# Four transformer layers on one core: per-engine event lists for the heads of the third layer

### What does this kernel compute?

```python
def even_layer(x, norm, w_in, gq_a, gk_a, rpb, gq_b, gk_b, w_out, ang_row, ang_col):
    h = rmsnorm(x, norm)
    qa, ka, va, qb, kb, vb, gate = _split(h @ w_in, SPLIT_E)   # 512,512,512,512,128,128,1024
    qa, ka = rmsnorm(qa, gq_a), rmsnorm(ka, gk_a)              # per head of 64
    oa = neighbourhood_attention(qa, ka, va, rpb)              # 8 heads
    qb, kb = rmsnorm(qb, gq_b), rmsnorm(kb, gk_b)
    # rotate halves of qb, kb by the row and the column angle
    ob = attend_blocks(qb, kb, vb, D_HEAD ** -0.5)             # 8 heads, 2 key heads
    o = jnp.concatenate([oa, ob], -1) * jax.nn.silu(gate)
    return o @ w_out                                           # added to x
```

### What does the change do?

Layer 2 gets an event list for each of TensorE, ScalarE, VectorE and GpSimd. The first pairs of heads stand among the remaining units of the input projection and the gate chunks, and the four units of the first output chunk stand among the last pairs. The two gate chunks share one pair of PSUM banks and leave them as raw gates, two copies of 128x512 for each chunk, one on ScalarE and one on VectorE. One SiLU over all 128x2048 gates follows the last of them. The weighted sums of the neighbourhood pairs leave PSUM ungated by ScalarE copies (`OS`), and are multiplied by their gates later (`MP`). All transposed probabilities are copied by ScalarE, where the engines took turns before. The score buffers go from three PSUM banks to two, and the softmax factors are formed for a pair at once. The lists of ScalarE and VectorE are cut here to their beginning, the place of the SiLU and the first products, and their end.

```diff
...
-                  ("w_in_e_2", 5), ("gate_e", 4), ("w_out_e_2", 2), ("w_in_o_2", 3), ("w_cq_b_2", 2),
+                  ("w_in_e_2", 5), ("gate_e", 2), ("w_out_e_2", 2), ("w_in_o_2", 3), ("w_cq_b_2", 2),
...
-    BANK[DENSE[_name]], BANK[DENSE[_name] + 1] = (0, 2) if _name == "w_out_e_2" else (2, 0)
+    BANK[DENSE[_name]], BANK[DENSE[_name] + 1] = 2, 0
+BANK.update({DENSE["w_in_e_2"] + c: bank for c, bank in enumerate((0, 2, 0, 2, 2))})
...
+                      ("gate_o", (2, 2)), ("gate_e", (2, 2))]:
...
+PE_2 = [("unit", 1, 0), ("unit", 1, 1), ("unit", 1, 2), ("unit", 1, 3), ("unit", 2, 0), ("unit", 2, 1), ("prep", 0),
+        ("unit", 2, 2), ("unit", 2, 3), ("unit", 3, 0), ("unit", 3, 1), ("prep", 2), ("unit", 3, 2), ("S", 0),
+        ("prep", 3), ("unit", 3, 3), ("prep", 1), ("S", 1), ("unit", 4, 0), ("unit", 4, 1), ("T", 0, 0), ("T", 0, 1),
+        ("S", 2), ("unit", 5, 0), ("unit", 5, 1), ("unit", 5, 2), ("unit", 5, 3), ("T", 1, 0), ("prep", 6),
+        ("PV", 0), ("S", 3), ("unit", 6, 0), ("prep", 4), ("T", 1, 1), ("unit", 6, 1), ("T", 2, 0), ("S", 4),
+        ("T", 2, 1), ("unit", 6, 2), ("unit", 6, 3), ("prep", 5), ("S", 5), ("PV", 1), ("T", 3, 0), ("PV", 2),
+        ("T", 3, 1), ("S", 6), ("T", 4, 0), ("T", 4, 1), ("PV", 3), ("out", 0, 0), ("S", 7), ("T", 5, 0),
+        ("T", 5, 1), ("PV", 4), ("T", 6, 0), ("PV", 5), ("T", 6, 1), ("out", 0, 1), ("T", 7, 0), ("T", 7, 1),
+        ("PV", 6), ("PV", 7), ("out", 0, 2), ("out", 0, 3)]
...
+ACT_2 = [("hi", 2, 0), ("hi", 2, 1), ("take", 0), ("SQ", "qa"), ("hi", 2, 2), ("hi", 2, 3), ("hi", 3, 0),
...
+         ("E", 3, 1), ("C", 2, 0), ("hi", 7, 3), ("E", 4, 0), ("E", 4, 1), ("C", 2, 1), ("gt", 6, 0), ("SILU",),
+         ("E", 5, 0), ("E", 5, 1), ("OS", 1), ("C", 3, 0), ("C", 3, 1), ("MH", 0), ("MH", 1), ("OS", 2), ("E", 6, 0),
...
+         ("MH", 6), ("hi", 8, 0), ("MH", 7), ("hi", 8, 1), ("hi", 8, 2), ("hi", 8, 3)]
...
+DVE_2 = [("GT",), ("lo", 2, 0), ("take", 0), ("lo", 2, 1), ("RED", "qa"), ("lo", 2, 2), ("lo", 2, 3), ("take", 1),
...
+         ("lo", 6, 3), ("SC", 3, 0), ("X", 4, 1), ("SC", 3, 1), ("gt", 6, 1), ("lo", 7, 0), ("SC", 4, 0),
+         ("X", 5, 0), ("X", 5, 1), ("D", 5), ("SC", 4, 1), ("MP", 0), ("lo", 7, 1), ("SC", 5, 0), ("MP", 1),
+         ("X", 6, 0), ("ML", 0), ("ML", 1), ("X", 6, 1), ("SC", 5, 1), ("lo", 7, 2), ("SC", 6, 0), ("MP", 2),
...
+         ("lo", 8, 1), ("lo", 8, 2), ("lo", 8, 3)]
...
+POOL_2 = [("POW", "qa"), ("WIN", 0), ("WIN", 1), ("POW", "ka"), ("WIN", 2), ("WIN", 3), ("WIN", 4), ("WIN", 5),
+          ("WIN", 6), ("POW", "qb"), ("WIN", 7), ("POW", "kb")]
...
-    def score_bank(stage, i):
-
-        return i % 3 if stage == "attn2" else i % 2
+    def unit_2(c, k):
+
+        return FIRST["w_in_e_2", c] + k if c < 7 else FIRST["w_out_e_2", c - 7] + k
+
+    def product_of(stage, p):
+
+        k = p - PAIR0[stage]
+        if stage == "attn2" and k < 4:
+            return osum[:, k, :]
+        lo = 1024 if stage == "attn2" else 0
+        return tmp[:, lo + (p % 2) * T:lo + (p % 2) * T + T]
+
+    def score_bank(i):
+
+        return i % 2
...
-        power("qa", hrs[:, 0:16], hss[:, 0:16], 16)
-        pool.wait_ge(sem("bias_in"), n_bias)
-        window(0)
-        power("ka", hrs[:, 16:32], hss[:, 16:32], 16)
-        window(1)
-        window(2)
-        power("qb", hrs[:, 32:48], hss[:, 32:48], 16)
-        power("kb", hrs[:, 48:52], hss[:, 48:52], 4)
-        for h in range(3, 8):
-            window(h)
+        powers = {"qa": (0, 16), "ka": (16, 16), "qb": (32, 16), "kb": (48, 4)}
+        for what, at in POOL_2:
+            if what == "POW":
+                lo, w = powers[at]
+                power(at, hrs[:, lo:lo + w], hss[:, lo:lo + w], w)
+            else:
+                if at == 0:
+                    pool.wait_ge(sem("bias_in"), n_bias)
+                window(at)
...
+        def sum_out(k):
+
+            p = PAIR0["attn2"] + k
+            act.wait_ge(pv_done, INST0["attn2"] + 2 * k + 2)
+            act.wait_ge(t_filled, max(FILL["prep2", j] for j in range(4)) + 1)
+            n.activation(osum[:, k, :], ps[:, OB + p % 2, 0:T], ACT.Copy).then_inc(sem("sums_out"), 1)
...
+                elif what == "gt":
+                    act.wait_ge(units_used, LAST["w_in_e_2", at[0]])
+                    g = 4 * (at[0] - 5)
+                    n.activation(gT[:, g:g + 2, :].rearrange("p b t -> p (b t)"), ps[:, BANK[DENSE["gate_e"]], :],
+                                 ACT.Copy).then_inc(acc_free[0], 1)
+                elif what == "SILU":
+                    for t in range(NT):
+                        act.wait_ge(acc_free[t], DENSE["gate_e"] + 2)
+                    every = gT[:, :, :].rearrange("p k t -> p (k t)")
+                    n.activation(every, every, ACT.Silu).then_inc(sem("gates2_ready"), 1)
+                elif what == "MH":
+                    mix_high("attn2", 2 * at[0] + 1)
...
         def mix_product(stage, e):
             p = inst_pair(stage, e)
-            dve.wait_ge(pv_done, INST0[stage] + e + 1)
-            if prods(stage, p) > 2:
+            src = ps[:, OB + p % 2, 0:T]
+            if stage == "attn2":
+                dve.wait_ge(sem("gates2_ready"), 1)
+            if 16 <= p < 20:
+                dve.wait_ge(sem("sums_out"), p - 15)
+                src = product_of(stage, p)
+            else:
+                dve.wait_ge(pv_done, INST0[stage] + e + 1)
+            if p >= 22 and prods(stage, p) > 2:
                 dve.wait_ge(mix_lo, lows(p) - 2)
-            v.tensor_tensor(tmp[:, (p % 2) * T:(p % 2) * T + T], ps[:, OB + p % 2, 0:T], gT[:, mix_tile(stage, p), :],
-                            ALU.mult).then_inc(mix_prod, 1)
+            v.tensor_tensor(product_of(stage, p), src, gT[:, mix_tile(stage, p), :], ALU.mult).then_inc(mix_prod, 1)
...
+        def scaled(stage, p, h):
 
             if h == 0:
-                factors_0(p)
-            k = INST0["attn0"] + 2 * p + h
-            v.tensor_scalar(prob[:, k % 4, 0:P], prob[:, k % 4, 0:P], fac[:, k, 0:1], None, ALU.mult)
+                factors(stage, p)
+            k = INST0[stage] + 2 * p + h
+            w = P if INST[stage][2 * p]["causal"] else T
+            v.tensor_scalar(prob[:, k % 4, 0:w], prob[:, k % 4, 0:w], fac[:, k, 0:1], None, ALU.mult)
             v.tensor_scalar(prob[:, k % 4, 256:512], prob[:, k % 4, 256:512], fac[:, k, 1:2], None, ALU.mult)\
              .then_inc(probs_ready, 1)
 
...
+                elif what == "gt":
+                    dve.wait_ge(units_used, LAST["w_in_e_2", at[0]])
+                    g = 4 * (at[0] - 5) + 2
+                    v.tensor_copy(gT[:, g:g + 2, :].rearrange("p b t -> p (b t)"), ps[:, BANK[DENSE["gate_e"]] + 1, :])\
+                     .then_inc(acc_free[1], 1)
+                elif what == "MP":
+                    mix_product("attn2", 2 * at[0] + 1)
+                elif what == "ML":
+                    mix_low("attn2", 2 * at[0] + 1)
...
+        def heads_2():
+
+            for what, *at in PE_2:
+                if what == "unit" and at[0] < 5:
+                    unit("w_in_e_2", at[0], DENSE["w_in_e_2"] + at[0], at[1])
+                elif what == "unit":
+                    gate_unit("w_in_e_2", at[0], DENSE["gate_e"] + at[0] - 5, at[1])
+                elif what == "out":
+                    for kk in range(2 * at[1], 2 * at[1] + 2):
+                        pe.wait_ge(mix_lo, lows(PAIR0["attn2"] + kk))
+                    unit("w_out_e_2", 0, DENSE["w_out_e_2"], at[1], mix_halves("attn2"))
+                elif what == "prep":
+                    name, count = (("qa_ready", 1), ("qa_ready", 1), ("ka_ready", 1), ("ka_ready", 1), ("qb_ready", 1),
+                                   ("qb_ready", 2), ("kb_ready", 1))[at[0]]
+                    pe.wait_ge(sem(name), count)
+                    transpose_blocks("prep2", at)
+                elif what == "S":
+                    if at[0] in (0, 4):
+                        for t in range(NT):
+                            pe.wait_ge(acc_free[t], DENSE["w_in_e_2"] + at[0] // 2 + 3)
+                    for k in {0: (0, 2), 2: (1, 3), 4: (4, 6), 6: (5,)}.get(at[0], ()):
+                        emptied(FILL["prep2", k])
+                    scores("attn2", 2 * at[0])
+                elif what == "T":
+                    transposed("attn2", 2 * at[0] + at[1])
+                elif what == "PV":
+                    weighted("attn2", 2 * at[0])
+
+        heads_2()
         project_out("w_out_e_2", "attn2", 6)
...
```

More of the change, by code:

```diff
@@ L203 @@
         number("prep1" if _kind == "fill" else "attn1", _at)
-for _name, _n in [("norm3", 4), ("hidden1", 1), ("norm5", 4), ("prep2", 7), ("attn2", 16), ("norm6", 4), ("lora", 2)]:
+PE_2 = [("unit", 1, 0), ("unit", 1, 1), ("unit", 1, 2), ("unit", 1, 3), ("unit", 2, 0), ("unit", 2, 1), ("prep", 0),
+        ("unit", 2, 2), ("unit", 2, 3), ("unit", 3, 0), ("unit", 3, 1), ("prep", 2), ("unit", 3, 2), ("S", 0),
```

(240 more changed lines are left out.)

16 lines of the change are left out of this document (2 added, 14 removed), and 15 rows, old and new, of tables (ACT_2, DVE_2).

### Where does the old version spend its time?

One profiled execution on the slowest core, in us unless ns is written; L12 is line 12 of the kernel. 1 busy time (PEld: TensorE's weight loads), 2 busy tenths in 40 slices (PEclk: granted clock), 3 DMA queues, 4 the chain that ended last, 5 costly groups with the idle time before them and its releaser, 6 DMA issues. The chain is left out here.

```text
span 959.4 us, 14607 instructions
## 1 busy us (share of the span) xinstructions
PE 892.7 (93%) x5540; PEld 758.7 (79%) x5540; DVE 633.1 (66%) x1160; ACT 486.4 (51%) x906; POOL 81.2 (8%) x87
## 2 busy tenths in 40 slices
PE   4999999999999999899999999989987699789788
PEld 3867679999988788667999998868885488678656
DVE  4788876555654588776555565457886947887454
ACT  4357845454543353764555444344536625446551
POOL 3000000000000000000000000006570000220010
PEclk9999999999999999999999999999999999999799
DMA  9664145555576565234755557649541046543101
GB/s 337 208 205 130 41 136 176 190 185 177 176 221 191 159 216 179 89 108 136 216 178 176 176 176 239 180 151 262 177 156 64 1 131 194 154 113 107 45 1 44
DMA packets 96789, 148.71 MB, mean 155 GB/s; under 512 B 6272, under 2 KB 59680, under 8 KB 96592
## 3 DMA queue, kind: packets, MB, share of 16 engines
q1 hardware_dynamic: 94512, 140.50, 47.0%
q10 hardware_dynamic: 1296, 4.87, 1.6%
q0 software_dynamic: 912, 2.41, 1.1%
HBM read 146.71 MB, written 1.05 MB: 154 GB/s over the span
## 5 line engine op out<-in xcount | busy, mean ns | idle before, releaser
L1145 DVE TENSOR_TENSOR w_lo<-w_raw,w_hi 128x1024 fp32r<-128x1024 f32 (+1 forms) x261 | 310.6, 1211 | 131.8 <-ACT w_hi L686 127.9
L686 ACT ACTIVATE w_hi<-w_raw 128x1024 fp32r<-128x1024 f32 (+1 forms) x261 | 266.4, 1041 | 144.5 <-DMA w_raw<-in_w_gate_up 55.6
L1934 PE MATMUL ps<-hT_hi,w_lo 128*128 128x256 f32 x704 | 199.6, 284 | 2.5 <-DVE w_lo L1145 1.9
L1936 PE MATMUL ps<-hT_lo,w_hi 128*128 128x256 f32 x704 | 199.2, 283 | 0.0
L1935 PE MATMUL ps<-hT_hi,w_hi 128*128 128x256 f32 x704 | 199.2, 283 | 0.0
L1934 PE MATMUL ps<-w_hi,hT_lo 128*128 128x512 f32 (+3 forms) x448 | 176.0, 393 | 11.6 <-DVE w_lo L1145 4.9
L1936 PE MATMUL ps<-w_lo,hT_hi 128*128 128x512 f32 (+3 forms) x448 | 170.8, 381 | 0.0
L1935 PE MATMUL ps<-w_hi,hT_hi 128*128 128x512 f32 (+3 forms) x448 | 170.8, 381 | 0.0
L1934 PEld LDWEIGHTS ps<-hT_hi,w_lo 128*128 128x128 f32 x704 | 135.1, 192 | 3.2 <-ACT z L755 2.1
L1935 PEld LDWEIGHTS ps<-hT_hi,w_hi 128*128 128x128 f32 x704 | 135.2, 192 | 0.0
L1936 PEld LDWEIGHTS ps<-hT_lo,w_hi 128*128 128x128 f32 x704 | 135.1, 192 | 0.0
(11 more groups left out here) (237 smaller groups left out, 1116.0 us busy)
## 6 DMA issues: line engine op xcount, KB each, us to landing
w_raw<-in_w_gate_up SPq DMA_DIRECT2D x176, 256.0 KB, 4.5
w_raw<-in_w_down SPq DMA_DIRECT2D x44, 512.0 KB, 4.3
w_raw<-in_w_in_e SPq DMA_DIRECT2D x38, 512.0 KB, 5.0
w_raw<-in_w_qkv_o SPq DMA_DIRECT2D x24, 512.0 KB, 4.3
w_raw<-in_w_in_o SPq DMA_DIRECT2D x20, 512.0 KB, 3.7
w_raw<-in_w_out_e SPq DMA_DIRECT2D x16, 512.0 KB, 3.8
w_raw<-in_w_out_o SPq DMA_DIRECT2D x16, 512.0 KB, 3.6
w_raw<-in_w_in_e SPq DMA_DIRECT2D x8, 268.0 KB, 5.2
```

The source lines that it names most:

```text
L686: n.activation(w_hi[:, u % RING, 0:size], w_raw[:, u % RING, 0:size], ACT.Copy).then_inc(hi_ready, 1)
L1145: v.tensor_tensor(w_lo[:, u % RING, 0:size], w_raw[:, u % RING, 0:size], w_hi[:, u % RING, 0:size].bitcast(F32), ALU.subtract).then_inc(lo ...
L1934: m.matmul(o, lhs[1], rhs[0], start=start, stop=False)
L1936: return m.matmul(o, lhs[0], rhs[1], start=False, stop=stop)
```

### How fast was the old version?

| | |
|---|---|
| time, median of 3 runs | 960.91 us (960.4 to 961.76) |
| the profiled execution's own time | 961.17 us |
| its span | 959.4 us |
| TensorE matmul busy | 892.7 us (93%) |
| VectorE busy | 633.1 us (66%) |
| ScalarE busy | 486.4 us (51%) |
| GpSimd busy | 81.2 us (8%) |

### Faster or slower?

The edit saved 1.6% of the run time.

The changed kernel takes 945.37 us (median of 4 runs, 943.45 to 947.69), the kernel before beside it 961.34 (960.4 to 963.01): ratio 0.9835, 95% interval 0.9815 to 0.9855, so 16 us are gone. The two profiled executions have spans of 959.4 and 943.5 us. Cut at the first matmul of layer 2's input projection and at the norm transposes that open layer 3, they compare as follows. First the kernel before, windows: ahead of layer 2, layer 2, layer 3 (length, busy of PE, PEld, DVE, ACT, POOL, clock, DMA share, GB/s).

A forecast was written before the change was run, and what follows sets the result against it. TensorE was taken as the limit while projection units run, no engine as full in the 41 us of attention. Of 17.7 us reachable idle 6 stay, 11.7 gained, plus perhaps 2 of latency: about 13, so 948 us, range 941 to 957.

The forecast's parts named there:

- The sum of about 13 us: Layer 2: 11.7 us of TensorE idle gained plus perhaps 2 us of latency, together about 13 us, giving 948 us.
- the idle time that stays: Tail of layer 2, after the last gate unit: 6 us of TensorE idle left, four output units as cover.
- the latency that comes back: Short matmuls of layer 2 whose latency showed in the gaps: perhaps 2 us more gained, an estimate.
- 17.7 us are within reach: Layer 2, projection and attention: TensorE idle 5.02 and 12.66 us, fillable by moving heads between projection chunks and gate units.
- SiLU amid exponentials: Layer 2, ScalarE: added work lying off TensorE, costing table loads of 1.28 us each.
- The lighter pieces: Layer 2: dropping VectorE's transposed copies, 8 of 0.587 us on ScalarE instead, frees VectorE.
- The way to slower: Layer 2: fixed orders block each other, heads stay exposed, some 5 us added work exposed: 966 us; chance of slower 0.09.

### Why was the prediction right, and where its sizes were off?

948 us were predicted (941 to 957), 945.37 measured. The main cause of the gain is the order: heads and units now stand in each other's waits. With every piece of the change kept and only the order put back, the kernel took 963.19 us against 960.25 before, no gain at all; with the new order it took 945.37 against 961.34 the first time and 949.24 against 962.25 the second. Up to 8 us of the 963.19 (an estimate from its trace) are a wait that the put-back lists made themselves, 2.79 us, and matmuls at a lower clock, so the pieces without the order are worth at most some 5 us, and the order carries most of the gain. The new order without the pieces was not run.

The sum of about 13 us agrees with the 13.4 us that layer 2 lost, in part by luck: two of its terms were mis-sized in opposite ways, the idle time that stays (6 us forecast, 3.3 measured) and the latency that comes back (2 us forecast, while TensorE's busy time did not fall). The other 2.5 of the 15.9 us between the profiled spans lie outside layer 2, where nothing was forecast, and are not told from the spread.

- *TensorE idles while bare heads run (heads with no units beside them), and units can fill it; 17.7 us are within reach.* Right. Cut at the first matmul of layer 2 and at layer 3's norm, TensorE idled 16.95 us before and idles 3.27 now, at equal busy time (127.81 and 128.06 us). Layer 2 takes 131.33 us instead of 144.76, 13.4 of the 15.9 us between the profiled spans. The Trainium skill, page "Perfetto Trace Analysis", section "Optimization Strategy", says that kernels with several regimes may gain by interleaving them; the trace agrees, 13.4 us here. By the Trainium skill, same page, section "Identifying the Most-Contended Engine", the busy share of weight loads tells more than that of matmuls: here that share of layer 2 rose from 72% (103.98 of 144.76) to 80% (104.88 of 131.33).
- *Six us idle stay at the tail.* Mis-sized: 3.27 us stay in all, 2.23 of them at one place. The late pairs need less cover than I gave them: with all four output units moved behind the last head, the trace has only two more waits, 1.9 us together, and the time was 948.67 against 949.24 us, the same within the runs' spread.
- *Two us of latency come back.* No row gave this term, and in the first trace it does not show: TensorE's busy time is equal, with 1.6 us of slow matmuls in it. In the three traces of the new order where these ran at the full clock, layer 2's busy time was 126.75 us (the SiLU pass as a copy), 126.17 (output units moved) and 126.05 (copies shared with VectorE), 1.1 to 1.8 under the kernel before. That it is latency that came back was not tested.
- *SiLU amid exponentials lies off TensorE's path.* Wrong in a small way. The pass and its two table loads, 4.5 us from 733.65 to 738.17, stand ahead of a pair's exponentials, and the next score matmuls wait for those, 2.23 us, because two score banks are all there are. ScalarE in the changed kernel:

```profile
733.65 1.28 ACT L1072 ACT_TABLE_LOAD   x1 [0.17 <-DVE z L1779]
734.95 1.91 ACT L1072 ACTIVATE z<-z 128x2048 f32<-128x2048 f32 x1
736.87 1.28 ACT L875 ACT_TABLE_LOAD   x1
738.17 0.47 ACT L875 ACTIVATE prob<-ps,negm 128x256 f32<-128x256 f32 x1
```

  With a plain copy in its place, which loads no table in the trace, that wait is 1.26 us, so the loads are worth 1.0 of it, and layer 2 is 1.9 us shorter; the median was 944.23 us, against 949.24 and 945.37 in the two measurements of the changed kernel. Behind the 2.23 us wait the changed kernel's matmuls ran at the lower clock in both its traces. Two other runs had the same wait without that, so it is not shown that the loads cause it. The Trainium skill, page "ScalarE: Activation LUTs", section "Table sets: the hidden batching unit", says that functions of two sets cost a load at each change; the trace agrees, with two loads of 1.28 us around one pass.
- *The lighter pieces help by freeing VectorE.* Not shown. With the old order they bring nothing (963.19 us, VectorE busy 24.36 of 40 us and TensorE about as idle as before). Within the new order, with half of the transposed copies back on VectorE, the kernel took 953.3 against 949.24 us (946.65 to 955.66, each beside its own measurement of the kernel before). In that run's trace the longest added wait, 3.00 us, came from the place of a copy in VectorE's list, in front of which VectorE itself stood idle for 4.08 us.
- *The way to slower: lists that block each other.* It did not come, but in traces it is there in small. VectorE's list puts the split of the first unit of chunk 2 ahead of its copy of chunk 0. That unit's weights had not landed (ScalarE, which splits first, waited 7.26 us for their DMA), so VectorE stood idle 4.87 us and made the copy at 664.97 us; before, it was made at 657.30, right behind the chunk. The kernel before, then the changed one:

```profile
657.30 0.69 DVE L1204 COPY z<-ps 128x512 f32<-128x512 f32 x1 [0.64 <-PE ps L1936]
```

```profile
662.66 1.06 ACT L743 ACTIVATE w_hi<-w_raw 128x1024 fp32r<-128x1024 f32 x1 [7.26 <-DMA w_raw<-in_w_in_e]
663.83 1.23 DVE L1205 TENSOR_TENSOR w_lo<-w_raw,w_hi 128x1024 fp32r<-128x1024 f32 x1 [4.87 <-ACT w_hi L743]
664.97 0.68 DVE L1264 COPY z<-ps 128x512 f32<-128x512 f32 x1
```

  TensorE then waits 0.47 us for the scaled heads in this execution; when the changed kernel was run again, VectorE waited 7.37 us there and TensorE 3.0. Those 2.5 us cover the difference between layer 2 in the two executions, 131.33 and 133.51 us. A copy ahead of the split would not wait for the weights; that was not tried.

### What carries over to other kernels?

Where one stretch leaves the matmul engine idle and a neighbouring stretch fills it, the idle time is what an interleaved order can return, and here the lighter pieces alone returned none of it. In a fixed list, look at what stands in front of an event: a function that needs another table, or a split that waits for a transfer, holds up all that is behind it. To price an order, put only the order back and keep the pieces, and look in that run's trace for waits that the put-back lists make themselves: in three runs here a few us of the result were such waits.

### What was not expected of the hardware?

After waits of 0.43 and 2.23 us within 5 us, TensorE ran at the lower of its clocks: 8 transposes took 1.97 us instead of 1.09, and the granted clock from 736 to 748 us was 0.86 of full speed. The same two waits and slow transposes are in the second trace of the changed kernel. The run with the output units moved had the same two waits, and its clock stayed at 1.00 from 733 to 760 us; the run with copies shared had them too, and its 8 transposes took 1.09 us. What decides between the two, no run here shows. With the old order and bare heads (waits up to 2.8 us) the granted clock over 40 us was 0.87, and the slower matmuls show as busy time: 131.61 us in layer 2 against 127.81 before.
